# Hybrid mixer and expert kernel: weight loads reordered, second query block of the first wave moved forward, ring places for gathered rows moved

## The edit

- SyncE's queue: the output weights (`B_WO`) are issued ahead of the values (`B_V`), on `qp_done`; the last query blocks (`B_PB`) follow the first (`B_PA`) on `o_done` in place of `v_done`, in slots 0 to 7 in place of 8 to 15.
- Units: 0 and 1 are now both of wave 0, 2 and 3 of wave 1. The query, the routing of unit 1 and the second wave's head outputs go ahead of the first dot.
- Places for gathered rows: 11 in place of 10 (the first three in `pa0` and `xr`, then four in the slots of value and output weights), 7 in place of 6 in the first round; gather 1 waits for the mixed tokens, gather 3 for the value heads.
- Before that, `rope` and `xo` have a semaphore each; the matmul for `max_u` and the turn of the second row roots change places. In `first_queries` the two halves of the query alternate.

```diff
-ROW_PLACES = ([A_R1 + 8192 * n for n in range(4)] + [A_R6 + 8192 * n for n in range(2)]
+ROW_PLACES = ([A_R7 + 8192] + [A_R6 + 8192 * n for n in range(2)] + [A_R3 + 8192 * n for n in range(4)]
               + [A_R4 + 8192 * n for n in range(4)])
-FIRST_PLACES, EARLY_PLACES, RING_FULL = 4, 6, 12
-WAVE_OF, HALF_OF = [0, 1, 0, 1], [0, 0, 1, 1]
+FIRST_PLACES, EARLY_PLACES, RING_FULL = 3, 7, 14
...
@@ sync
-            sp.dma_start(xo[:, :, :], x_own_turned).then_inc(rope_loaded, 16)
+            sp.dma_start(xo[:, :, :], x_own_turned).then_inc(xo_loaded, 16)
...
             for b in range(B_O, B_V):
                 load_block(b)
+            sp.wait_ge(qp_done, 4)
+            for b in range(B_WO, B_PA):
+                load_block(b)
             sp.wait_ge(rs_done, WAVES)
             sp.wait_ge(xs_lo, 1)
             sp.wait_ge(g_up, 2)
             for b in range(B_V, B_WO):
-                load_block(b)
-            sp.wait_ge(qp_done, 4)
-            for b in range(B_WO, B_PA):
                 load_block(b)
...
             for b in range(B_PA, B_PB):
                 load_block(b)
-            sp.wait_ge(v_done, 2 * WAVES)
+            sp.wait_ge(o_done, WAVES)
             for b in range(B_PB, B_END):
                 load_block(b)
@@ gpsimd
+                if n == 1:
+                    pool.wait_ge(px_done, 4 * WAVES)
                 if n == FIRST_PLACES:
-                    pool.wait_ge(px_done, 4 * WAVES)
+                    pool.wait_ge(v_done, 2 * WAVES)
@@ scalar
             exp_gates(0)
+            head_roots(1)
+            expert_query(1)
             for n in range(GATHERS):
                 expert_diagonal(n)
-                if n == 0:
-                    head_roots(1)
                 if n == 1:
                     keep_own(1)
+                if n == 2:
+                    exp_gates(1)
+                if n == 3:
                     own_norm(1)
                     own_twice(1)
-                    expert_query(1)
...
@@ vector
-            dve.wait_ge(rope_loaded, 32)
+            dve.wait_ge(rope_loaded, 16)
             turn_keys(0, 0)
             turn_keys(0, 1)
+            dve.wait_ge(xo_loaded, 16)
...
             gate_mask(0)
+            head_outputs(1)
+            turned_outputs(1)
+            route_sides(1)
+            route_pairs(1)
+            route_rest(1)
             for n in range(GATHERS):
                 dot(n)
                 if n == 0:
-                    head_outputs(1)
-                    turned_outputs(1)
+                    gain_own(1)
                 if n == 1:
-                    gain_own(1)
                     turned_own(1)
...
@@ tensor
             pe.wait_ge(g_kept, 2)
             turn_projected(0)
-            turn_r(1)
+            pe.wait_ge(k_turned, 6)
             pe.wait_ge(g_up, 1)
             pe.wait_ge(table_loaded, 64)
-            nc.tensor.matmul(B_OUT[0], ind, gb[U_ROWS, 0:NA], start=True, stop=True)
+            nc.tensor.matmul(U_OUT[0], ind, gu[U_ROWS, SEG0], start=True, stop=True)
+            nc.tensor.matmul(B_OUT[0], ind, gb[U_ROWS, 0:NA], start=True, stop=True).then_inc(u_done, 1)
             pe.wait_ge(qt_ready, 2)
             turned_scores(0)
             turn_projected(1)
+            turn_r(1)
             token_scores(0, 0)
-            pe.wait_ge(r_read, 2)
-            nc.tensor.matmul(U_OUT[0], ind, gu[U_ROWS, SEG0], start=True, stop=True).then_inc(u_done, 1)
...
             for k in range(KD):
                 head_values(1, k)
-            start_sum(0)
-            add_expert(0)
+            first_queries(1)
+            key_scores(1, 1)
             turn_outputs(1)
             residual(1)
             project_out(1)
-            add_expert(1)
+            start_sum(0)
+            add_expert(0)
             turn_own(1)
             join_squares(1)
             own_twice(1)
             start_sum(1)
-            first_queries(1)
-            key_scores(1, 1)
-            for n in range(2, GATHERS):
-                if n == 17:
+            for n in range(1, GATHERS):
+                if n == 13:
                     first_queries(2)
...
```

More of the change, by code:

```diff
@@ L58 @@
            + [(8 + s, 0) for s in range(8)] + [(16 + s, int(s < 4)) for s in range(8)]
-           + [(24 + s, 0) for s in range(8)] + [(8 + s, 1) for s in range(8)])
+           + [(24 + s, 0) for s in range(8)] + [(s, 2) for s in range(8)])
 assert len(SLOT_OF) == B_END
@@ L181, in mixer_peer_kernel @@
         pr = [place("pr0", A_PMR + 1152, [P, NA]), place("pr1", A_PMR + 4480, [P, TOK])]
-        pts = [place(f"pts{w}", A_R7 + 1024 * w, [P, 2 * P], F32R) for w in range(WAVES)]
-        pt = [place("pt0", A_R7 + 2048, [P, 2, 2 * P]), place("pt1", A_R7 + 4096, [P, 4, 2 * P])]
+        pts = [place("pts0", A_R7, [P, 2 * P], F32R), place("pts1", A_R7 + 24576, [P, 2 * P], F32R)]
+        pt = [place("pt0", A_R7 + 1024, [P, 2, 2 * P]), place("pt1", A_R7 + 4096, [P, 4, 2 * P])]
         pa = [place(f"pa{w}", A_R7 + 8192 + 8192 * w, [P, KD, 2 * P]) for w in range(WAVES)]
-        t_w = place("t_w", A_R7 + 24576, [P, WAVES, 2 * P])
+        t_w = [place("t_w0", A_R7 + 3072, [P, 2 * P]), place("t_w1", A_R7 + 25600, [P, 2 * P])]
         silu = place("silu", A_R7 + 26624, [P, WAVES, P])
@@ L193, in mixer_peer_kernel @@
         qx = place("qx", A_R7 + 33792, [P, 2, P])
-        hgd = [place(f"hgd{w}", A_R7 + 8192 + 8192 * w, [P, D]) for w in range(WAVES)]
-        gmask = place("gmask", A_R7 + 12288, [P, 2, TOPK, Q])
+        hgd = [place(f"hgd{w}", A_R7 + 16384 * w, [P, D]) for w in range(WAVES)]
+        gmask = [place("gmask0", A_PMR + 3072, [P, TOPK, Q]), place("gmask1", A_XRES, [P, TOPK, Q])]
         sel_t = place("sel_t", A_XO, [P, 4, P])
@@ L207, in mixer_peer_kernel @@
         diag = place("diag", A_PMR + 2048, [P, DRING, Q])
-        y_out = place("y_out", A_PMR + 3072, [P, WAVES, QUARTER])
+        y_out = place("y_out", A_GU, [P, WAVES, QUARTER])
         topv = place("topv", A_GB, [P, 2, TOPK])
@@ L232, in mixer_peer_kernel @@
         g_row = lambda k: vecs[:, V_GAIN + k:V_GAIN + k + 1]
-        first_loaded, wg_loaded, own_loaded, rope_loaded, turn_loaded, table_loaded, late_loaded, stored = (
-            sem(n) for n in ("first_loaded", "wg_loaded", "own_loaded", "rope_loaded", "turn_loaded", "table_loaded", "late_loaded", "stored"))
+        first_loaded, wg_loaded, own_loaded, rope_loaded, xo_loaded, turn_loaded, table_loaded, late_loaded, stored = (
+            sem(n) for n in ("first_loaded", "wg_loaded", "own_loaded", "rope_loaded", "xo_loaded", "turn_loaded", "table_loaded", "late_loaded", "stored"))
         chunk_loaded = [sem(f"chunk_loaded{n}") for n in range(5)]
@@ L257, in mixer_peer_kernel @@
                              "wo_done"))
-        mv_ready, hrs_ready, hg_ready, h_squared, h_ready, ht_done, ht_ready, joined, sel_ready, dup_done, dup_ready = (
-            sem(n) for n in ("mv_ready", "hrs_ready", "hg_ready", "h_squared", "h_ready", "ht_done", "ht_ready", "joined", "sel_ready", "dup_done", "dup_ready"))
+        mv_ready, hrs_ready, hg_ready, h_ready, ht_done, ht_ready, joined, sel_ready, dup_done, dup_ready = (
+            sem(n) for n in ("mv_ready", "hrs_ready", "hg_ready", "h_ready", "ht_done", "ht_ready", "joined", "sel_ready", "dup_done", "dup_ready"))
         pq_done, pqr_ready, pqt_done, qx_ready, sc_done, sc_cut, sc_used, top_known = (
             sem(n) for n in ("pq_done", "pqr_ready", "pqt_done", "qx_ready", "sc_done", "sc_cut", "sc_used", "top_known"))
-        norm_ready, dist_ready, exp_ready, routed, dotted, gated, diag_ready, added, y_done, y_squared, y_joined, last_ready, out_ready = (
-            sem(n) for n in ("norm_ready", "dist_ready", "exp_ready", "routed", "dotted", "gated", "diag_ready", "added", "y_done", "y_squared", "y_joined", "last_ready", "out_ready"))
+        norm_ready, dist_ready, exp_ready, routed, dotted, gated, diag_ready, added, y_squared, y_joined, last_ready, out_ready = (
+            sem(n) for n in ("norm_ready", "dist_ready", "exp_ready", "routed", "dotted", "gated", "diag_ready", "added", "y_squared", "y_joined", "last_ready", "out_ready"))
         block = ctx.enter_context(nc.Block())
@@ L478, in keep_r @@
                 act.wait_ge(r_mm, c + 1)
-                src = ps[:, 0, 0:NA] if c == 0 else ps[:, 2, 0:NB]
+                src = ps[:, 0, 0:NA] if c == 0 else ps[:, 5, 0:NB]
                 cols = slice(0, NA) if c == 0 else slice(NA, TOK)
@@ L548, in gate_outputs @@
                 act.wait_ge(o_done, w + 1)
-                nc.scalar.activation(t_w[:, w, :], ps[:, w, 0:2 * P], ACT.Exp, scale=neg_r[:, w:w + 1])
+                nc.scalar.activation(t_w[w][:, :], ps[:, w, 0:2 * P], ACT.Exp, scale=neg_r[:, w:w + 1])
                 nc.scalar.mul(silu[:, w, :], ps[:, w, P:2 * P], row_r[:, w:w + 1]).then_inc(o_read, 1)
@@ L573, in keep_own @@
                 act.wait_ge(hg_ready, w + 1)
```

(94 more changed lines are left out.)

## What the kernel has to compute

```python
def reference(x, meta_tokens, norm1_w, w_in, gate_bias, m_norm_w, r_norm_w, w_out, norm2_w,
              peer_w_query, peer_sub_keys, peer_w_down, peer_w_up, final_norm_w):
    h = jnp.concatenate([meta, x], axis=1)                      # 16 meta tokens ahead of 512
    h = h + mixer_sublayer(h, ...)                              # mLSTM heads and retention heads, y @ w_out
    h = h + peer_ffn(rmsnorm(h, norm2_w[0]), ...)
    return rmsnorm(h, final_norm_w)[:, N_META:]

def peer_ffn(x, w_query, sub_keys, w_down, w_up):               # 8 heads, 128x128 experts, 16 per head and token
        q = (xb @ w_query).astype(F32).reshape(TB, PEER_HEADS, 2, PEER_QDIM // 2)
        s = jnp.einsum('thpd,pnd->thpn', q, sub_keys.astype(F32))
        s1, i1 = lax.top_k(s[:, :, 0], PEER_TOPK)
        s2, i2 = lax.top_k(s[:, :, 1], PEER_TOPK)
        cand = (s1[..., :, None] + s2[..., None, :]).reshape(TB, PEER_HEADS, PEER_TOPK * PEER_TOPK)
        ...
        top, sel = lax.top_k(cand, PEER_TOPK)
        eidx = jnp.take_along_axis(cidx, sel, axis=-1)
        gate = jax.nn.softmax(top, axis=-1)
        u = jnp.take(w_down, eidx, axis=0)
        act = jax.nn.gelu(jnp.einsum('thkd,td->thk', u, xb).astype(F32), approximate=False)
        vv = jnp.take(w_up, eidx, axis=0)
        return jnp.einsum('thk,thkd->td', (gate * act).astype(xb.dtype), vv)
```

## The kernel as it stood

| | before |
|---|---|
| time, median of 3 runs | 362.51 us (361.07 to 363.45) |
| profiled execution, its own time | 362.4 us |
| its span, slowest core (core 5) | 360.6 us |
| spans of the 8 cores | 352.4 to 360.6 us |
| busy: PE, PE weight load, DVE, ACT, POOL | 59%, 36%, 50%, 32%, 25% |
| DMA moved | 104.51 MB, mean 290 GB/s |
| of it gathers (software queue) | 67.11 MB |
| chain of waits: DMA, PE, SyncE's queue, DVE | 45%, 20%, 12%, 10% |

### One profiled run, no edit

One profiled execution on the slowest core, in us unless ns is written; L12 is line 12 of the kernel. 1 busy time (PEld: TensorE's weight loads), 2 busy tenths in 40 slices (PEclk: granted clock), 3 DMA queues, 4 the chain that ended last, 5 costly groups with the idle time before them and its releaser, 6 DMA issues.

```text
span 360.6 us, 5430 instructions; the slowest of 8 cores (352.4 to 360.6 us)
## 1 busy us (share of the span) xinstructions
PE 213.6 (59%) x2174; PEld 129.3 (36%) x2174; DVE 180.5 (50%) x441; ACT 116.5 (32%) x299; POOL 89.9 (25%) x82
## 2 busy tenths in 40 slices
PE   0999977889994899696133391339323432433331
PEld 0999533677761588363000160007000000100000
DVE  0694986452450081447643349744694544443340
ACT  1575335231110124654142231432115221441224
POOL 0650000101000033112843434341623554340000
PEclk9999998999997599898655577557855555555555
DMA  6999999349999009999999999999999999999960
GB/s 108 313 303 349 333 312 352 126 117 289 328 325 351 25 8 282 330 342 340 327 324 346 340 336 344 333 344 343 320 324 341 338 345 337 340 337 345 328 253 15
DMA packets 21354, 104.51 MB, mean 290 GB/s; under 512 B 2608, under 2 KB 4016, under 8 KB 13136
## 3 DMA queue, kind: packets, MB, share of 16 engines
q0 software_dynamic: 9216, 67.11, 55.4%
q1 hardware_dynamic: 12112, 37.05, 32.0%
HBM read 103.89 MB, written 0.26 MB: 289 GB/s over the span
## 4 chain that ended last, share of the span: by engine, by line
DMA 45%; PE 20%; SPq 12%; DVE 10%; ACT 5%; issue 4%; POOL 3%; POOLq 0%; ACTq 0%; DVEq 0%; PEldq 0%
DMA rows<-in_w_experts,eidx 36%; SPq L303 7%; PE ps L1258 5%; DMA wb<-in_w_blocks 5%; DMA xo<-in_x_own_turned 4%; PE ps L1200 4%; POOL rows L400 3%; PE ps L1302 3%; DVE rows L950 2%; DVE kshift L705 2%; PE ps L1237 1%; SPq L306 1%; DVE krot L706 1%; PE ps L1289 1%; PE ps L1015 1%
## 5 line engine op out<-in xcount | busy, mean ns | idle before, releaser
L1302 PE MATMUL ps<-rows,diag 128*32 128x256 f32 x512 | 62.3, 589 | 111.6 <-ACT diag L604 111.4
L950 DVE SCALAR_TENSOR_TENSOR rows<-rows,hgd 128x1024 f32<-128x1024 f32 x64 | 78.1, 1225 | 85.2 <-DMA rows<-in_w_experts,eidx 85.1
L400 POOL DMA_INDIRECT rows<-in_w_experts,eidx x64 | 75.6, 1181 | 160.1 <-PE ps L1302 106.5
L1302 PEld LDWEIGHTS ps<-rows,diag 128*32 128x32 f32 x512 | 13.5, 135 | 157.2 <-ACT diag L604 155.7
L599 ACT ACTIVATE acts<-dots,stat 128x1 f32<-128x1 f32 x64 | 18.8, 294 | 124.9 <-DVE rows L950 124.7
L1258 PE MATMUL ps<-wb,hg_t 128*32 128x128 f32 x512 | 24.1, 351 | 6.6 <-DMA wb<-in_w_blocks 6.6
L1200 PE MATMUL ps<-pt,xr 128*128 128x256 f32 x96 | 24.1, 389 | 0.0
L1258 PEld LDWEIGHTS ps<-wb,hg_t 128*32 128x32 f32 x512 | 18.4, 142 | 12.4 <-DMA wb<-in_w_blocks 9.0
L604 ACT ACTIVATE diag<-gmask,acts 128x32 f32<-128x32 f32 x64 | 20.6, 321 | 2.1
L1200 PEld LDWEIGHTS ps<-pt,xr 128*128 128x128 f32 x96 | 17.6, 198 | 2.1
L677 DVE SCALAR_TENSOR_TENSOR xa_l<-xa_raw,vecs,xa_h 128x288 fp32r<-128x288 f32 x8 | 10.6, 1366 | 11.5 <-ACT xa_h L420 11.5
(11 more groups left out here) (228 smaller groups left out, 376.8 us busy)
## 6 DMA issues: line engine op xcount, KB each, us to landing
wb<-in_w_blocks SPq DMA_DIRECT2D x52, 512.0 KB, 16.7
xr<-in_x_rows SPq DMA_DIRECT2D x4, 512.0 KB, 14.1
wk_raw<-in_wk_chunks SPq DMA_DIRECT2D x3, 512.0 KB, 9.3
xb_raw<-in_x_second SPq DMA_DIRECT2D x2, 512.0 KB, 11.8
rows<-in_w_experts,eidx POOLq DMA_INDIRECT x64, 26.7
xa_raw<-in_x_first SPq DMA_DIRECT2D x3, 288.0 KB, 9.4
rope<-in_rope SPq DMA_DIRECT2D x1, 544.0 KB, 13.5
wk_raw<-in_wk_chunks SPq DMA_DIRECT2D x2, 256.0 KB, 5.8
```

Source lines behind the costliest of these rows:

```text
L400: nc.gpsimd.indirect_dma_start(out=rows[j][:, :, :].rearrange("p a d -> p (a d)"), out_offset=None, in_=w_experts, in_offset=bass.Indirect ...
L950: nc.vector.scalar_tensor_tensor(rows[j][:, 0, :], rows[j][:, 0, :], 1.0, hgd[w][:, :], ALU.mult, ALU.mult, accum_out=dots[:, u, k:k + 1]) ...
L1302: ins = nc.tensor.matmul(ps[tile32(a), w, 0:QUARTER], diag[:, n % DRING, :], rows[place_of(n)][:, 1, a * QUARTER:(a + 1) * QUARTER], start ...
```

## Forecast, written ahead of the run

DMA engines bound the kernel, 3.1 us per gather: gathers from about 127 us, a 6 us hole, then 57 gathers from 152 to 328 us; a 10.5 us tail gives span 339, time 341 us, range 334 to 350.

## Measured

Change in run time: -0.81%.

The changed kernel took 359.11 us (median of 13 runs) against 361.5 us for the kernel before in the same rounds: ratio 0.9919, 95% interval 0.9895 to 0.9942. The forecast was 341 us.

A forecast was written before the change was run, and what follows sets the result against it.

The forecast's parts named there:

- What bounds the kernel: From 180 us on, DMA engines busy 0.99 at 339 GB/s; 64 gathers of about 3.1 us, 198 us in all.
- The loads and the first query: Output weights issued early fill the 60 to 75 us DMA hole; the first query block ends about 11 us sooner.
- the parts ahead: Ahead of the first query: rope semaphore frees part of a 5.1 us wait, earlier max_u matmul helps; 4 us for both.
- The start of the gathers: Mixed tokens end near 126 us and not 142; gathers run without a break from about 127 us.
- The new hole: After gathers 1 to 6, DMA engines idle about 6 us, to 152 us; the seventh refill comes near 150 us.
- The mis-sized term: Wait for the first add, behind second query, second wave's outputs and second routing (about 10 us): a hole of about 6 us.
- The strongest way to the other side: Ring's first round: add, second norm and routing wait across three engines, DMA empty over 20 us; 366 us; slower had 0.02.

## Review

### Why the prediction missed

**What bounds the kernel: right.** The forecast took the DMA engines' time as the bound, 3.1 us for each of the 64 gathers, with no bytes removed. From 180 us on the changed kernel moves 340 GB/s at a share of 0.99, against 339 before, and the tail from the last landing to the end is 10.5 us in both.

**The loads and the first query: right in sum, not in its terms.** The DMA share from 60 to 75 us went from 0.43 to 1.00, and the first unit's query ended at 109.7 and not at 124.6 us, 15 us sooner on the slowest cores, as forecast. The forecast was 11 us for the weights and 4 us for the parts ahead. The query started 7 us earlier and took 7 to 8 us less (7.3 us in place of 14.9, with 2.3 us of waits for weights left), so that the sum came out is luck in part. Over all eight cores it ended 12 us sooner. With the order of the loads undone, and all else kept, TensorE waited for the second query's blocks until 168.8 us, and the kernel took 385.5 us and not 359.1: the new order of the units needs the early query blocks.

**The start of the gathers: 4 us too early.** The forecast had the mixed tokens, for which the second gather waits, ready near 126 us, and the gathers without a break from 127 us. On the slowest core it was 129.7 us, against 142.0 before. The stream of gathers itself moved by much less: before, the first four gathers did not wait for the mixed tokens, and were issued from 131.9 us on. The changed kernel issued one gather at 117.7 us and the next at 129.7 us.

**The new hole: the step that failed.** The forecast had a hole of 6 us in the DMA engines' time behind the first seven gathers, with the first refill (the first gather into a place used before, which waits for the first add on TensorE) near 150 us and all others right behind it, so that data flows without a break from 152 us. On the slowest core the first refill was issued at 157.3 us, the second at 164.4 us, and the full rate was reached near 168 us, 16 us later than forecast; the last gather landed at 344.8 and not at 328 us. That is the main cause of the outcome: about 13 us of the DMA engines' time between 150 and 170 us stand empty (share 0.34, where the kernel before had 1.00), while the seven places of the first round wait for their adds. From 120 to 170 us the engines idle for 23.4 us, against 15.3 us before, and this takes back nearly all of the 8.6 us won by closing the hole at 60 to 75 us. When the first dots and adds were put back ahead of the second routing, and the second wave's norm behind the fifth add, with the gathers as early as in the changed kernel, the kernel took 348.5 us (ratio to before 0.9631 in place of 0.9919). The first refill then came at 136.5 to 144.3 us, and the DMA share from 150 to 170 us was 0.98 on the fastest core and 0.75 on the slowest.

The mis-sized term has three parts on the slowest core:

- The first add came 7 us late. Some 4 us of that is the late start. Another 4 us are pauses of TensorE in the second query, 8.1 us for 128 matmuls that took 3.68 us on another core; the forecast had them at full pace. The routing took 9 us where some 10 were forecast. When gathers 1 to 6 were held until that query was through, it took 3.68 us on every core, the first refill came at 147 to 151 us on every core, and the kernel took 351.0 us, 8 us less, although its gathers started 4 to 9 us later. The cores that had paused gained (median span 353.3 to 346.3 us on cores 0 to 3), the others did not (346.7 and 347.4 us on cores 4 to 7). So the start of the gathers was not what set the end; the first refill was.
- The second refill came 7.1 us behind the first and not at once. Between the first and the second add TensorE turns and doubles the second wave's rows.
- The fifth and later refills waited for ScalarE, which had five table loads of 1.28 us in 9 us (unit 1's exponentials, the second norm, and back to the gate function). The Trainium skill ("ScalarE: Activation LUTs", What ACT_TABLE_LOAD costs) has about 1283 ns for the load, which the trace shows five times, and about 1380 ns for a drain with every switch. The trace does not agree on the drain here: the load at 159.92 is followed by its activation at 161.21, and by the next load at 161.63.

With the work of the last two parts behind the seventh add the second refill came 1.65 us behind the first, and the kernel took 352.0 us, 7 us less. That run moved both at once, so how the 7 us divide between TensorE's rows and the table loads is not shown.

These gains do not add up, since all three fill one hole: held gathers and late norm together gave 352.8 us, no less than the held gathers alone.

**Why the slowest core gained least.** The pauses fall on the four cores of one die. In the profiled run of the changed kernel cores 0 to 3 had a median span of 353.3 us (355.9 before) and cores 4 to 7 one of 346.7 us (357.8 before). On the best core, with the first refill at 149 us and the last gather landed at about 332.5 us, the forecast was nearly met; the metric takes the worst.

**The strongest way to the other side** was named as this mechanism: a first round of the ring with empty DMA engines for over 20 us, and 366 us in all. It came at two thirds of that size, 13 us, and the range of 334 to 350 us left no room for it.

**What stays open.** TensorE's pauses moved with the gathers: when these were held, in two runs, the query had none on any core, and they stood in the output projection. What makes them, and what picks the die, is not shown.

### What to carry to other kernels

With a ring of places, an earlier first transfer can be worth nothing by itself: compare what the ring holds (here 7 places of 3.1 us, 22 us) with the time from the first issues to the first release (here 27.6 us from the second gather) and on to the next ones, and keep all that is not needed for a release out of that stretch, on every engine. Here the second wave's norm, with its table loads and turned rows, cost 7 us where it stood behind the first add, and moving it and the routing of 9 us both gave 10 us. Idle spots in one hole are not to be summed: once one edit has filled it, the next one gains nothing.

### What the runs showed of the hardware

- TensorE paused for 0.2 to 1.3 us at a time, three to nine times, soon after gathers began to flow, on the four cores of one die and hardly on the other (one pause of 0.7 us at most). The die was cores 0 to 3 in the changed kernel and in the run with held gathers and late norm, and cores 4 to 7 in the three runs that moved the dots, the norm or the gathers alone. The kernel before and the one with the loads undone have two such pauses of 0.3 to 0.4 us on each of cores 0 to 3, in the value heads, and none on cores 4 to 7.
- Weight blocks of 0.52 MB issued beside six gathers in flight came one in 4.7 us, against 1.5 us as worked out from 340 GB/s. In that stretch of the run with the loads undone the blocks moved at 108 GB/s and the gathers at 214 GB/s; once the gathers were through, the blocks had 340 GB/s. The Trainium skill ("DMA: Bandwidth & Descriptors", Queues, rings and completion order) says that each DMA engine takes its queues in turn, packet by packet. The trace agrees: from 146 to 160 us core 4 has 372 packets of 4 KB of the blocks and 364 of 8 KB of the gathers, nearly one for one, and so half the bytes for the blocks.
